# Attention scores of a whole item in one pair of PSUM banks, and a third bank for all other matmuls

### What does this kernel compute?

```python
def diff_attn_rows(q1, q2, k1, k2, v, qpos, kpos, key_real, slopes, lam):
    dist = jnp.abs(qpos[:, None] - kpos[None, :]) * key_real[None, :]
    bias = -slopes[:, None, None] * dist[None]
    s1 = jnp.einsum('bqhd,bkhd->bhqk', q1, k1) * scale + bias
    s2 = jnp.einsum('bqhd,bkhd->bhqk', q2, k2) * scale + bias
    attn = jax.nn.softmax(s1, axis=-1) - lam * jax.nn.softmax(s2, axis=-1)
    return jnp.einsum('bhqk,bkhe->bqhe', attn, v)

merged = jax.nn.sigmoid(ga) * (y_a @ w_ba) + jax.nn.sigmoid(gb) * (y_b @ w_bb)
h = h + merged @ w_o
h = h + (jax.nn.silu(n @ w_gate) * (n @ w_up)) @ w_down   # n = rms_norm(h)
```

### What was edited?

The scores of an item always stand in banks 0 and 1; one exponential reads both (128x1024), and on the diagonal one VectorE instruction adds the bias to both. The next item's scores wait for that whole exponential. The sums of the values move to banks 2 to 4, and the ring has banks 5 to 7. `Order` gets three banks, the new wait, and new costs (1.07 us for the exponential, 1.4 us for the bias).

```diff
-        self.bank = [0.0, 0.0]
+        self.bank = [0.0, 0.0, 0.0]
...
-            rd["s"] = self.run("pe", [("half", n - 1)], 0.84 if it.get("ty", -1) >= 0 else 0.41) + 0.15
-            for half in range(2):
-                if it["bias"]:
-                    rd["b"] = self.run("dve", ["s"], 0.7) + 0.1
-                rd["p", n] = self.run("act", ["b" if it["bias"] else "s", ("pv", n - 2)], 0.6) + 0.12
-                if half == 0:
-                    rd["half", n] = rd["p", n]
+            rd["s"] = self.run("pe", [("p", n - 1)], 0.84 if it.get("ty", -1) >= 0 else 0.41) + 0.15
+            if it["bias"]:
+                rd["b"] = self.run("dve", ["s"], 1.4) + 0.1
+            rd["p", n] = self.run("act", ["b" if it["bias"] else "s", ("pv", n - 2)], 1.07) + 0.12
...
-        return 3 + ri // 3, (ri % 3) * 129, ri
+        return 2 + ri // 3, (ri % 3) * 129, ri
...
-        return (2 * n + half) % 3
...
-        return 6 + ring[name]["j"] % 2
+        return 5 + ring[name]["j"] % 3
...
-            if j >= 2:
-                on, count = ring_no[j - 2]["free"]
+            if j == 0:
+                pe.wait_ge(a_first, count1["a"])
+                pe.wait_ge(v_first, count1["v"])
+            if j >= 3:
+                on, count = ring_no[j - 3]["free"]
...
-                    pe.wait_ge(a_p, 2 * n - 1)
+                    pe.wait_ge(a_p, n)
...
-                for half in range(2):
...
-                        act.activation(out=Pt[n % 2][:, half, :], in_=PS3[:, sbank(n, half), :], func=AF.Exp, scale=0.125,
-                                       bias=cst[:, col:col + 1]).then_inc(a_p, 1)
...
+                    act.activation(out=Pt[n % 2][:, :, :], in_=PS3[:, 0:2, :], func=AF.Exp, scale=0.125,
+                                   bias=cst[:, col:col + 1]).then_inc(a_p, 1)
...
-                for s in range(2):
-                    sb = PS3[:, sbank(it["n"], s), :]
...
-                    ve.scalar_tensor_tensor(out=sb, in0=wtab[:, off:off + 512], scalar=-8.0 * SLOPE_A[it["h"]],
-                                            in1=sb, op0=ALU.mult, op1=ALU.add).then_inc(v_b, 1)
+                ve.scalar_tensor_tensor(out=PS3[:, 0:2, :], in0=wtab[:, off:off + 512].unsqueeze(1).broadcast_to([128, 2, 512]),
+                                        scalar=-8.0 * SLOPE_A[it["h"]], in1=PS3[:, 0:2, :], op0=ALU.mult,
+                                        op1=ALU.add).then_inc(v_b, 1)
```

More of the change, by code:

```diff
@@ L225, in claim @@
     def claim(self, name):
-        self.of[name] = self.jobs % 2
+        self.of[name] = self.jobs % 3
         self.jobs += 1
@@ L408, in when @@
             it = st[1]
-            need = [("half", it["n"] - 1)] + ([("q", it["T"])] if it["tile_start"] else [])
+            need = [("p", it["n"] - 1)] + ([("q", it["T"])] if it["tile_start"] else [])
         elif k == "v":
@@ L424, in when @@
             if first:
-                rd["bank"] = self.bank[self.jobs % 2]
+                rd["bank"] = self.bank[self.jobs % 3]
                 need = need + ["bank"]
@@ L697, in oreg @@
         ri = qb * 2 + s
-        return 3 + ri // 3, (ri % 3) * 129, ri
-    def sbank(n, half):
-        return (2 * n + half) % 3
+        return 2 + ri // 3, (ri % 3) * 129, ri
     def rbank(name):
-        return 6 + ring[name]["j"] % 2
+        return 5 + ring[name]["j"] % 3
     def freed(name):
@@ L854, in program_tensor @@
                     for s in range(2):
-                        ins = pe.matmul(PS3[:rows, sbank(n, s), :], lhsT=kt[s * 64:(s + 1) * 64, :],
+                        ins = pe.matmul(PS3[:rows, s, :], lhsT=kt[s * 64:(s + 1) * 64, :],
                                         rhs=QT[T % 2][s * 64:(s + 1) * 64, it["h"], :], start=True, stop=True)
@@ L861, in program_tensor @@
                         for g in range(2):
-                            pe.matmul(PS3[:, sbank(n, g), :], lhsT=ident[:, :], rhs=bwt[:, it["ty"], g, :],
+                            pe.matmul(PS3[:, g, :], lhsT=ident[:, :], rhs=bwt[:, it["ty"], g, :],
                                       start=True, stop=False, skip_group_check=True)
                     for g in range(2):
-                        ins = pe.matmul(PS3[:rows, sbank(n, g), :].rearrange("p (r q) -> p r q", q=128),
+                        ins = pe.matmul(PS3[:rows, g, :].rearrange("p (r q) -> p r q", q=128),
                                         lhsT=KTb[g * 64:(g + 1) * 64, c0:c0 + rows],
@@ L872, in program_tensor @@
                 n, rows, blk = it["n"], it["rows"], it["blk"]
-                pe.wait_ge(a_p, 2 * n + 2)
+                pe.wait_ge(a_p, n + 1)
                 if it["first"] and it["grp"] > 0:
@@ L886, in program_tensor @@
                         for r in range(4):
-                            ins = pe.matmul(PS3[:, 3 + g, r * 65:(r + 1) * 65],
+                            ins = pe.matmul(PS3[:, 2 + g, r * 65:(r + 1) * 65],
                                             lhsT=Pt[n % 2][:rows, g, r * 128:(r + 1) * 128], rhs=Vb[:rows, blk + 1, g, :],
@@ L1029, in program_scalar @@
                     act.wait_ge(t_pv, n - 1)
-                for half in range(2):
[L1031 to L1037, removed]
-                        act.activation(out=Pt[n % 2][:, half, :], in_=PS3[:, sbank(n, half), :], func=AF.Exp, scale=0.125,
-                                       bias=cst[:, col:col + 1]).then_inc(a_p, 1)
-                    else:
-                        act.activation(out=Pt[n % 2][:rows, half, :], in_=PS3[:rows, sbank(n, half), :], func=AF.Exp,
-                                       scale=0.125).then_inc(a_p, 1)
+                if it["bias"]:
+                    act.wait_ge(v_b, it["nb"] + 1)
+                else:
+                    act.wait_ge(t_s, n + 1)
+                if it["br"] == "A" and it["gname"] != "diag":
+                    h = it["h"]
+                    col = h * 32 + (4 * T - blk) if it["gname"] == "below" else 128 + h * 32 + (blk - 4 * T - 4)
+                    act.activation(out=Pt[n % 2][:, :, :], in_=PS3[:, 0:2, :], func=AF.Exp, scale=0.125,
+                                   bias=cst[:, col:col + 1]).then_inc(a_p, 1)
+                else:
+                    act.activation(out=Pt[n % 2][:rows, :, :], in_=PS3[:rows, 0:2, :], func=AF.Exp,
+                                   scale=0.125).then_inc(a_p, 1)
             elif k == "G" and st[4] == 1:
@@ L1151, in program_vector @@
                 ve.wait_ge(t_s, it["n"] + 1)
-                for s in range(2):
-                    sb = PS3[:, sbank(it["n"], s), :]
-                    off = 384 - 128 * (it["blk"] - 4 * it["T"])
-                    ve.scalar_tensor_tensor(out=sb, in0=wtab[:, off:off + 512], scalar=-8.0 * SLOPE_A[it["h"]],
-                                            in1=sb, op0=ALU.mult, op1=ALU.add).then_inc(v_b, 1)
+                off = 384 - 128 * (it["blk"] - 4 * it["T"])
+                ve.scalar_tensor_tensor(out=PS3[:, 0:2, :], in0=wtab[:, off:off + 512].unsqueeze(1).broadcast_to([128, 2, 512]),
+                                        scalar=-8.0 * SLOPE_A[it["h"]], in1=PS3[:, 0:2, :], op0=ALU.mult,
+                                        op1=ALU.add).then_inc(v_b, 1)
             elif k == "v" and st[1]["last"] and st[1]["br"] == "A":
@@ L1167, in program_vector @@
                 if gname == "diag":
-                    pieces = [(3, 0, 0, 387, 0), (4, 0, 3, 387, 0), (5, 0, 6, 258, 0)]
+                    pieces = [(2, 0, 0, 387, 0), (3, 0, 3, 387, 0), (4, 0, 6, 258, 0)]
                 else:
-                    pieces = [(3, 0, 0, 258, 0), (3, 258, 2, 129, 1), (4, 0, 3, 129, 1), (4, 129, 4, 258, 2), (5, 0, 6, 258, 3)]
+                    pieces = [(2, 0, 0, 258, 0), (2, 258, 2, 129, 1), (3, 0, 3, 129, 1), (3, 129, 4, 258, 2), (4, 0, 6, 258, 3)]
                 base = 256 if gname == "below" else 272
@@ L1188, in program_vector @@
                 ve.wait_ge(t_pv, it["n"] + 1)
-                ov = PS3[:, 3:5, 0:260].rearrange("p g (r e) -> p g r e", e=65)
+                ov = PS3[:, 2:4, 0:260].rearrange("p g (r e) -> p g r e", e=65)
                 chain(ve.tensor_tensor(out=d8[:, 0, :].rearrange("p (g r) -> p g r", g=2), in0=ov[:, :, :, 64],
```

### What does the profiler show before the change?

How to read it: one execution, slowest core, us unless ns; L and a number is a source line. 1 busy time by engine, 2 the same in 40 slices (tenths; PEclk the granted TensorE clock), 3 DMA queues, 4 the chain that set the end, 5 groups by cost and what they waited for, 6 DMA issues and landing times.

```text
span 2690.7 us, 50653 instructions; the slowest of 8 cores (2654.5 to 2690.7 us)
## 1 busy us (share of the span) xinstructions
PE 2521.5 (94%) x17296; PEld 1220.5 (45%) x17296; DVE 1049.5 (39%) x1899; ACT 1365.9 (51%) x2334; POOL 440.7 (16%) x596
## 2 busy tenths in 40 slices
PE   5999989899799999999999999999999999999898
PEld 2444434344344444444444444444444444444333
DVE  3333201012343454345444543453444354435532
ACT  2222246465366556656565666556655655655211
POOL 3011012012210221122112211221131122102200
PEclk9889989999899999999999999999999999999999
DMA  9966387955883363346234532543264336322542
GB/s 187 188 133 142 85 215 165 184 144 195 191 162 99 142 212 116 97 146 228 99 99 160 198 115 83 198 173 108 82 221 147 110 101 244 123 93 79 212 131 96
DMA packets 164290, 397.10 MB, mean 148 GB/s; under 512 B 23936, under 2 KB 72832, under 8 KB 159952
## 3 DMA queue, kind: packets, MB, share of 16 engines
q1 hardware_dynamic: 104304, 308.48, 35.3%
q0 software_dynamic: 59744, 85.39, 16.5%
HBM read 357.09 MB, written 88.64 MB: 166 GB/s over the span
## 4 chain that ended last, share of the span: by engine, by line
PE 82%; DMA 8%; DVE 3%; issue 2%; ACT 2%; POOL 1%; SPq 1%; DVEq 0%; ACTq 0%; POOLq 0%
PE psf L958 23%; PE psf L973 12%; PE psf L881 12%; PE psf L855 8%; PE psf L913 5%; DMA g_scr<-gst 5%; PE psf L937 4%; PE psf L925 4%; PE psf L816 2%; PE psf L789 2%; PE psf L801 2%; PE psf L813 2%; PE psf L862 2%; PE psf L865 1%; PE psf L887 1%
## 5 line engine op out<-in xcount | busy, mean ns | idle before, releaser
L1038 ACT ACTIVATE Pt<-psf,cst 128x512 bf16<-128x512 f32 x1160 | 733.8, 684 | 354.8 <-PE psf L855 351.8
L958 PE MATMUL psf<-mT,Wr 128*128 128x512 bf16 x2816 | 702.3, 381 | 8.2 <-DVE tg L1267 3.9
L1041 ACT ACTIVATE Pt<-psf 128x512 bf16<-128x512 f32 (+1 forms) x572 | 322.4, 591 | 362.3 <-DVE psf L1155 218.8
L881 PE MATMUL psf<-kvv,Pt 128*128 128x129 bf16 x5664 | 442.1, 222 | 22.8 <-DVE ybb L1198 7.3
L881 PEld LDWEIGHTS psf<-kvv,Pt 128*128 128x128 bf16 x5664 | 368.1, 98 | 187.7 <-issue 68.2
L958 PEld LDWEIGHTS psf<-mT,Wr 128*128 128x128 bf16 x2816 | 239.3, 98 | 300.0 <-issue 96.5
L973 PE MATMUL psf<-Wr,hidT 128*128 128x512 bf16 x1408 | 352.9, 380 | 0.5 <-issue 0.2
L855 PE MATMUL psf<-qt,kvk 64*128 64x512 bf16 x1416 | 277.1, 387 | 26.1 <-ACT Pt L1041 13.3
L913 PE MATMUL psf<-Zt,Wg 128*128 128x512 bf16 x1024 | 257.9, 388 | 21.6 <-ACT gst L1050 21.6
L1267 DVE SCALAR_TENSOR_TENSOR tg<-tg,psf 128x512 f32<-128x512 f32 x176 | 120.7, 686 | 308.0 <-ACT tg L1068 308.0
L1155 DVE SCALAR_TENSOR_TENSOR psf<-wtab,psf 128x512 f32<-128x512 f32 x256 | 165.0, 690 | 114.1 <-PE psf L855 113.7
(11 more groups left out here) (116 smaller groups left out, 2119.1 us busy)
## 6 DMA issues: line engine op xcount, KB each, us to landing
Wr<-w_scr SPq DMA_DIRECT2D x320, 512.0 KB, 4.2
g_scr<-gst SPq DMA_DIRECT2D x128, 256.0 KB, 5.0
sgG<-g_scr SPq DMA_DIRECT2D x64, 512.0 KB, 12.3
kvv<-v_scr POOLq DMA_DIRECT2D x16, 1032.0 KB, 8.3
xt<-x SPq DMA_DIRECT2D x32, 512.0 KB, 7.2
kvk<-k_scr POOLq DMA_DIRECT2D x16, 1024.0 KB, 5.3
h<-x SPq DMA_DIRECT2D x32, 512.0 KB, 5.6
out<-h SPq DMA_DIRECT2D x32, 512.0 KB, 3.2
```

What stands on the lines that cost most here:

```text
L881: ins = pe.matmul(PS3[:, ob, oo:oo + 129], lhsT=Pt[n % 2][:rows, s, qb * 128:(qb + 1) * 128], rhs=va, start=(it["first"] and ri % 3 == 0), ...
L958: ins = pe.matmul(bank(rbank(name)), lhsT=w[:, c * 256 + f % 2 * 128:c * 256 + (f % 2 + 1) * 128], rhs=mT[:, c, :], start=(c == 0), stop=( ...
L1038: act.activation(out=Pt[n % 2][:, half, :], in_=PS3[:, sbank(n, half), :], func=AF.Exp, scale=0.125, bias=cst[:, col:col + 1]).then_inc(a_ ...
L1041: act.activation(out=Pt[n % 2][:rows, half, :], in_=PS3[:rows, sbank(n, half), :], func=AF.Exp, scale=0.125).then_inc(a_p, 1)
```

### How fast was the old version?

| what | value |
|---|---|
| median of 3 runs | 2664.8 us (2662.19 to 2674.5) |
| the profiled execution's own time | 2692.48 us |
| its span on the slowest core | 2690.7 us |
| TensorE busy | 2521.5 us, 94% |
| ScalarE busy | 1365.9 us, 51% |
| VectorE busy | 1049.5 us, 39% |
| TensorE granted clock, mean by core | 0.975 to 0.988 |
| chain that ended last | TensorE 82%, DMA 8%, VectorE 3%, ScalarE 2% |
| exponential with a bias column, L1038 | x1160, 733.8 us busy, mean 684 ns |
| TensorE at L855 waiting for that exponential | 12.8 us, 18 times |

### Faster or slower?

New time over old: 1.019, so slower.

The changed kernel takes 2717.2 us (median of 4 runs, 2713.4 to 2725.6), against 2667.0 us for the kernel before in runs beside it: 1.019 times as long, with a 95% interval of 1.016 to 1.022. Ratios here compare executions in which no die as a whole ran at a lowered clock; some medians further down hold disturbed ones, so there the ratio counts, not the median.

What follows compares the result with a forecast made beforehand. The prediction took TensorE to bound the kernel. Some 8 us back at the gates and 2 to 4 us in the rest, with the scores' waits unchanged, made about 10 us less: 2655 us, between 2632 and 2688 us.

Steps and rivals of the forecast that it cites:

- TensorE bounds the kernel; only its idle time can be won: TensorE busy 94% of the span near full clock, no matmul removed; only idle time from a full buffer winnable.
- The exponential over both banks takes 1.05 to 1.1 us: ScalarE, per item: one exponential of 1.05 to 1.1 us replaces two of 1.27 us together, gaining some 0.2 us.
- The whole exponential just fits under the values and one part of other work, and the order was remade for it: Steady order, per item: next scores wait about 1.62 us, within the 1.66 us of TensorE work with one part.
- The scores' waits on the exponential stay about as they are: TensorE's scores waiting for ScalarE's exponential: 13.3 us in the larger row, expected about unchanged.
- The third bank brings about 10 us: TensorE's waits for a bank: some 8 of 21.6 us back at the gates, 2 to 4 us in the rest.
- The strongest way to the other side: 0.05 us late for each of the 866 items, 2698 us: ScalarE's exponential, often behind a tanh, ends late: 43 us waits less 10 us; chance of over 0.5% slower 0.23.

### Why was the prediction wrong?

It forecast 2655 us and the kernel took 2717 us, outside its range of 2632 to 2688.

The main cause of the loss is the chain of the 128 diagonal items, on which VectorE adds a bias before the exponential. With one pair of score banks, the next scores must wait for the bias of both banks (1.23 us) and then the exponential of both (1.02 us). With the bias left out, the changed kernel took 0.980 of the time of the kernel before (2619.7 us); with it 1.019. The same omission in the kernel before changed its time by 0.25%. So this chain, with the order made around it, costs the changed kernel about 3.9% of the time before (1.019 - 0.980), more than the 2.2% that the change gains on everything else. In the traces of the seven tiles of steady work between the first and the last projection of branch outputs, it is 102 us: 57 us because the same matmuls run at a lower clock, 45 us because TensorE idles longer.

Point by point:

- *TensorE bounds the kernel; only its idle time can be won.* The first half held. The second overlooked the clock: over those seven tiles TensorE idled equally long before and after (87.7 and 88.1 us) and was busy 48 us longer with the same matmuls, at a granted clock of 0.96 instead of 0.99. With useless matmuls put into the gaps the clock came back to 0.99 and the stretch went from 1891 to 1866 us in spite of 54 us of added work.
- *The exponential over both banks takes 1.05 to 1.1 us.* It took 1.02 us without and 1.11 us with a bias column: about right.
- *The whole exponential just fits under the values and one part of other work, and the order was remade for it.* **This is the step that failed.** It was reckoned for the ordinary item, and for that it held: in the same seven tiles TensorE's scores of branch A waited 14.3 us for exponentials with a bias column, before 7.6. It left the diagonal items out of the sum, though the diff showed the bias as one instruction of 1.4 us ahead of the exponential. For them scores to the end of the exponential took 3.20 us in the item looked at, not 1.62. And the order did cover them, but with parts of other work that branch B needed: in the order of tiles 1 to 7 the parts per diagonal item rose from 2.3 to 3.7, and in tiles 1 to 6 those per item of branch B fell from 1.4 to 0.6. So the wait appeared in another stage, as 34 us at the scores of branch B, together with a clock at the 1.2 GHz level for some of each tile (0.57 over 29 us of one). Part of this is the order's own doing: the next scores came on average 0.89 us after the exponential had ended, about one part of other work more than the chain needed. No run priced the bias in the order at its measured 1.23 us, so how much of the loss that would remove stays open.
- *The scores' waits on the exponential stay about as they are.* They went from 26.1 to 41.0 us at branch A, and from 0.4 to 34.1 us at branch B.
- *The third bank brings about 10 us.* The wait of the gates fell by 5 us, from 21.6 to 16.5, where 8 us were forecast. But all that the change gives where no bias stands in the way was far larger than that sum: without bias on both sides it gained 2.2%, and its seven tiles took 1789 us against 1854 us. How this divides between the third bank and the whole-item scores rests on few executions: with a ring of two banks again the seven tiles took 1811 us, so the bank would be 22 us of those 65, more than the forecast.
- *The strongest way to the other side: 0.05 us late for each of the 866 items, 2698 us.* The direction came true, the mechanism didn't: the 738 items without bias pay little (with no bias anywhere the scores waited 12.3 us for exponentials in the seven tiles), and the 128 with bias pay for all.

Three more runs bear on the cause. With 18 parts of each tile held back for branch B, the ratio was 1.011: some two fifths of the loss went, and the waits moved to branch A, as long in sum as before. With the diagonal items done in halves again (bias and exponential overlapped, VectorE no less busy, and the order made for it) the ratio was 1.004, with an interval of 0.997 to 1.011. And the kernel before without its bias was no faster, so VectorE's work as such was never the price.

### What carries over to other kernels?

Where a buffer is made coarser, work out the longest chain that now stands between two uses of it, for each kind of item and not for the common one alone: 128 of 866 items undid a 2.2% gain here. Other work that covers a long chain is not free when its amount is fixed; ask which later stage loses it, and read from the trace whether the schedule covers the chain or overshoots it. And where TensorE is the bound, gaps bunched in one stage cost their own length and then the clock of what follows.

### What did the runs show of the hardware?

One instruction over two PSUM banks saved less than half an instruction: ScalarE 1.02 us against 1.19 us for two back to back (1.11 against 1.27 with a bias column), VectorE 1.23 against 1.29 us. The page "ScalarE: Activation LUTs" of the Trainium skill (What ACT_TABLE_LOAD costs) gives 186 ns and 0.833 ns per element, and some 93 ns more for a bias column: by it an estimate of 1.04 and 1.13 us, within 2% of the 1.024 and 1.113 us here.

TensorE's granted clock fell to its lower level without a wait longer than 1.2 us: in the tile shown the engine had waited 0.48, 0.47 and 1.20 us, with matmuls between, before the same pair of matmuls first took 0.86 instead of 0.59 us. I had not expected a fall there.
